# A streaming encoder layer: bias in 64-row products, block-diagonal sample keys, first loads in one order

**Profile.** One profiled execution on the slowest core, in us unless ns is written; L12 is line 12 of the kernel. 1 busy time (PEld: TensorE's weight loads), 2 busy tenths in 40 slices (PEclk: granted clock), 3 DMA queues, 4 the chain that ended last, 5 costly groups with the idle time before them and its releaser, 6 DMA issues.

```text
span 997.8 us, 31969 instructions; the slowest of 8 cores (985.9 to 997.8 us)
## 1 busy us (share of the span) xinstructions
PE 893.2 (90%) x11880; PEld 624.7 (63%) x11880; DVE 666.7 (67%) x1265; ACT 576.9 (58%) x1155; POOL 278.2 (28%) x431
## 2 busy tenths in 40 slices
PE   1676989999499999999999999999999999999772
PEld 1554765766377666677767767667676766665441
DVE  2477867677276777767777767768676776677442
ACT  3244546666266656666666665756566667656432
POOL 2435412323022222222222222222122222222122
PEclk9788999999799999999999999999999999999887
DMA  9779926775856666756766675665767676556951
GB/s 272 250 245 303 241 52 137 126 138 114 132 115 100 119 145 107 122 114 110 124 114 111 115 126 118 122 118 123 126 119 122 124 119 125 131 122 94 151 98 54
DMA packets 272106, 134.65 MB, mean 135 GB/s; under 512 B 253264, under 2 KB 257744, under 8 KB 268752
## 3 DMA queue, kind: packets, MB, share of 16 engines
q1 hardware_dynamic: 265184, 119.94, 60.9%
q0 software_dynamic: 5904, 6.36, 5.0%
q10 hardware_dynamic: 864, 6.29, 1.9%
HBM read 57.61 MB, written 19.94 MB: 78 GB/s over the span
## 4 chain that ended last, share of the span: by engine, by line
PE 65%; DMA 15%; DVE 7%; issue 4%; SPq 3%; ACT 3%; POOL 1%; DVEq 0%; ACTq 0%; POOLq 0%
PE bk L570 26%; PE bk L664 10%; PE bk L565 7%; DMA PT<-Pe 7%; PE bk L651 5%; PE bk L654 4%; PE scores L601 3%; PE pv L631 3%; DMA late<-rel 3%; PE scores L608 3%; PE bk L674 2%; DMA KC<-wa 2%; SPq L1173 2%; DMA late<-late 1%; DVE nm L953 1%
## 5 line engine op out<-in xcount | busy, mean ns | idle before, releaser
L570 PE MATMUL bk<-xsT,Win 128*128 128x128 bf16 x6336 | 387.6, 222 | 16.9 <-DVE xsT L867 8.4
L570 PEld LDWEIGHTS bk<-xsT,Win 128*128 128x128 bf16 x6336 | 364.9, 99 | 26.7 <-issue 20.0
L786 ACT ACTIVATE Pe<-scores,nm 128x640 bf16<-128x640 f32 (+5 forms) x264 | 197.6, 753 | 105.0 <-DVE nm L953 104.2
L953 DVE TENSOR_REDUCE nm<-scores 128x1 f32<-128x640 f32 (+5 forms) x264 | 193.8, 772 | 55.8 <-PE scores L608 42.6
L664 PE MATMUL bk<-Wg,late 128*128 128x512 bf16 x528 | 130.2, 391 | 12.9 <-DMA late<-late 11.6
L565 PE MATMUL bk<-Win,xsT 128*128 128x512 bf16 x528 | 124.2, 383 | 3.0 <-ACT Win L709 1.6
L1092 POOL TENSOR_TENSOR xr<-xr,gt 128x512 f32<-128x512 f32 x66 | 84.5, 1281 | 116.2 <-DVE gt L997 115.3
L985 DVE SCALAR_TENSOR_TENSOR xr<-bk,st,xr 128x512 f32<-128x512 f32 x66 | 49.2, 749 | 69.3 <-PE bk L654 69.3
L664 PEld LDWEIGHTS bk<-Wg,late 128*128 128x128 bf16 x528 | 50.0, 100 | 69.9 <-issue 19.7
L1059 POOL TENSOR_TENSOR st<-st,cst 128x1 f32<-128x1 f32 x99 | 28.6, 289 | 220.4 <-ACT late L792 136.1
L565 PEld LDWEIGHTS bk<-Win,xsT 128*128 128x128 bf16 x528 | 49.0, 98 | 55.0 <-issue 5.5
(11 more groups left out here) (124 smaller groups left out, 1068.1 us busy)
## 6 DMA issues: line engine op xcount, KB each, us to landing
xr<-xa SPq DMA_DIRECT2D x33, 512.0 KB, 4.4
ya<-xr SPq DMA_DIRECT2D x33, 512.0 KB, 3.1
Wg<-wa SPq DMA_DIRECT2D x6, 1024.0 KB, 15.0
KC<-wa SPq DMA_DIRECT2D x5, 1024.0 KB, 7.2
PT<-Pe SPq DMA_TRANSPOSE x264, 3.2
Wout<-wa SPq DMA_DIRECT2D x4, 1024.0 KB, 15.6
VC<-wa SPq DMA_DIRECT2D x4, 1024.0 KB, 7.5
pT<-pa POOLq DMA_DIRECT2D x33, 64.0 KB, 2.9
```

Of the source, the lines that this page charges most:

```text
L570: i = T_.matmul(bank[:, 128 * j:128 * j + 128], lhsT=Win[:, d, f:f + 128], rhs=X[:, d, :], start=(d == 0), stop=(d == 7), skip_group_check ...
L786: S_.activation(out=Pe[:, j % 2, e, lo:hi], in_=scores_ps[:, e, lo:hi], func=AF.Exp, bias=nm[:, n % 2, h:h + 1], accum_out=su[:, n % 2, h: ...
L953: V_.tensor_reduce(out=nm[:, n % 2, h:h + 1], in_=scores_ps[:, e, keys_from(n):keys_to(n)], axis=mybir.AxisListType.X, op=ALU.max, negate= ...
```

**Timings so far.**

| what | value |
|---|---|
| time, 3 runs | median 1000.23 us (998.28 to 1052.38) |
| profiled execution | 998.8 us, span of its slowest core (core 1) 997.8 us |
| spans of the 8 cores | 985.9 to 997.8 us, mean granted clock 0.964 to 0.971 |
| busy share of the span | PE 90%, DVE 67%, ACT 58%, POOL 28% |
| PE busy, 0 to 130 us | 81.7 of 130 us (sum of nine stretches) |
| PE busy, 400 to 600 us | 197.75 of 200 us, granted clock 1.00 |
| PE busy, 900 to 998 us | 66.3 of 98 us (sum of seven stretches) |
| DMA share, 30:40, 40:50, 50:60, 60:80, 80:100 us | 0.89, 0.47, 0.51, 0.99, 1.05 |
| chain of waits, by engine | PE 65%, DMA 15%, DVE 7%, issue 4%, SP's queue 3%, ACT 3% |

**Computes.**

```python
h, bg, cg, zc, q, k, v, za = project_in(rmsnorm(x, norm_in), w_in)     # 1024 -> 8 x 512
u = cg * h
yc = bg * short_conv(u_ext, conv_w, S) * silu(zc)                       # 3 taps
# own chunk of 64 frames + 8 chunks before it; the sample streams: 512 cached keys + their own 32
s = einsum('...qhd,...khd->...hqk', q, k) * HEAD_DIM ** -0.5 + rel_bias[:, clip(rel, -128, 128) + 128]
ya = einsum('...hqk,...khd->...qhd', softmax(s), v) * silu(za)          # 8 heads of 64
x = x + concatenate([rmsnorm(yc), rmsnorm(ya)]) @ w_out
x = x + sigmoid(rmsnorm(x) @ w_gate) * (p @ w_proj)
y = rmsnorm(x)
```

**Patch.** Six things change. (1) SP alone issues the first loads, in the order small, x0, L0, L1, x1, x2, L2, x3, L3, rel, L4, L5 (L is a chunk of weights; ACT issued the first six chunks before), and POOL waits for the small constants only where it reads them. (2) The bias table holds the two heads of a pair in the two halves of the partitions, with value and rest side by side: its input is 128x768 instead of 128x1536, DVE's preparation shrinks alike, and scores adds it in 64-row products, 16 instead of 8 for a head pair, each with 64 rows. (3) In tile 32 the scores of the new keys lie block-diagonally in columns 512 to 639, over a mask written before (mask_streams), so that the products with the new values are one 128-row product on V itself; the DMA that moved V to VN (move_values) is gone. The maximum and exponential of tile 32 go over 640 columns instead of 544. (4) The caches of keys and values are loaded in quarters, 32 DMAs instead of 8, the first half of them spread over tiles 8 to 23. (5) DMA issue order, due times and modelled lengths of the planner are new, so that every engine's order changes. (6) The plan's waits of "slack" hold only from tile 4 on.

The diff, cut to its core:

```diff
-PERIOD = 25.97
...
-THEN = {"q": -4.66, "k": -2.37, "h": 4.48, "c": 9.84, "v": 14.66, "a": 15.54, "b": 17.84, "z": 20.86, "S": 15.78, "st": 34.78, "wo": 52.38, "g": 69.22}
-SECOND, RAMP = 93.3, 32.51
+PERIOD = 25.77
...
+THEN = {"q": -2.77, "k": -3.48, "h": 2.83, "c": 12.62, "v": 12.82, "a": 20.07, "b": 20.07, "z": 18.46, "S": 15.54, "st": 35.91, "wo": 52.68, "g": 65.85}
+SECOND, RAMP = 93.1, 21.0
...
-    begin = [("x", 0, 0), ("x", 1, 0), ("x", 2, 0), ("x", 3, 0), ("rel", 0, 0)]
+    begin = [("x", 0, 0), ("L", 0, 0), ("L", 1, 0), ("x", 1, 0), ("x", 2, 0), ("L", 2, 0), ("x", 3, 0), ("L", 3, 0), ("rel", 0, 0), ("L", 4, 0), ("L", 5, 0)]
...
-    for c in range(NCHUNK):
-        work["L", c, 0] = (LOADER if c >= 6 else "ACT", 0.45, [("W", i, 0) for i in range(NW) if CHUNK_OF[i] == tenant(c)], c - 40.0, 0.0)
+    for c in range(6, NCHUNK):
+        work["L", c, 0] = (LOADER, 0.45, [("W", i, 0) for i in range(NW) if CHUNK_OF[i] == tenant(c)], c - 40.0, 0.0)
...
     for j in range(4):
         for what, unit in (("ck", "S"), ("cv", "V")):
-            follows = [(unit, SAMPLE, j - 2)] if j > 1 else [*cast_before(NW), ("P", 8, "q")]
-            work[what, 0, j] = ("POOL", LENGTH[what], follows, due_times(SAMPLE)[unit, SAMPLE, 0] - 40 if j < 2 else due_times(SAMPLE)[unit, SAMPLE, j - 2] + 3, 0.0)
+            for s in range(4):
+                if j > 1:
+                    work[what, s, j] = ("POOL", LENGTH[what], [(unit, SAMPLE, j - 2)], due_times(SAMPLE)[unit, SAMPLE, j - 2] + 3, 0.0)
+                else:
+                    i = 8 * j + 4 * (what == "cv") + s
+                    work[what, s, j] = ("POOL", LENGTH[what], [*cast_before(NW), ("P", 8 + i, "b")], due_times(9 + i)["P", 9 + i, "q"], 0.0)
...
@@ -576,22 +574,26 @@
                 PE.wait_ge(s_q, n + 1)
                 PE.wait_ge(s_k, n + 1)
                 PE.wait_ge(s_exp, 2 * (4 * n + j))
+                if n in (0, SAMPLE):
+                    PE.wait_ge(s_mask, 2 if n else 1)
                 if n == 0:
-                    PE.wait_ge(s_mask, 1)
                     PE.wait_ge(s_tab2, 3)
                     PE.wait_ge(s_g32, 3)
                 Q = QT[:, n % XT, j, :]
                 if n == SAMPLE:
-                    PE.wait_ge(s_ck[j % 2], 16 * (j // 2 + 1))
+                    PE.wait_ge(s_ck[j % 2], 64 * (j // 2 + 1))
                     own = 128 * (n % RING)
                     for s in range(4):
                         for e in range(2):
                             q = Q[64 * e:64 * e + 64, 32 * s:32 * s + 32]
                             T_.matmul(scores_ps[32 * s:32 * s + 32, e, 0:512], lhsT=q, rhs=KC[64 * e:64 * e + 64, j % 2, 512 * s:512 * s + 512], start=True, stop=False, skip_group_check=True, tile_position=(64 * e, 32 * s))
-                            T_.matmul(scores_ps[32 * s:32 * s + 32, e, 512:544], lhsT=q, rhs=KT[64 * e:64 * e + 64, j, own + 32 * s:own + 32 * s + 32], start=True, stop=False, skip_group_check=True, tile_position=(64 * e, 32 * s))
-                    for e in range(2):
-                        T_.matmul(scores_ps[:, e, 384:512], lhsT=pick[:], rhs=T[:, 2 * j + e, 0:128], start=False, stop=True, skip_group_check=True)
-                        i = T_.matmul(scores_ps[:, e, 512:544], lhsT=pick[:], rhs=T[:, 2 * j + e, 128:160], start=False, stop=True, skip_group_check=True)
+                            T_.matmul(scores_ps[32 * s:32 * s + 32, e, 512 + 32 * s:544 + 32 * s], lhsT=q, rhs=KT[64 * e:64 * e + 64, j, own + 32 * s:own + 32 * s + 32], start=True, stop=False, skip_group_check=True, tile_position=(64 * e, 32 * s))
+                    for w in range(2):
+                        for s in range(4):
+                            for e in range(2):
+                                r = slice(64 * e, 64 * e + 64)
+                                T_.matmul(scores_ps[32 * s:32 * s + 32, e, 384:512], lhsT=pick[r, 32 * s:32 * s + 32], rhs=T[r, j, w, 0:128], start=False, stop=(w == 1), skip_group_check=True, tile_position=(64 * e, 32 * s))
+                                i = T_.matmul(scores_ps[32 * s:32 * s + 32, e, 512 + 32 * s:544 + 32 * s], lhsT=pick[r, 32 * s:32 * s + 32], rhs=T[r, j, w, 128:160], start=False, stop=(w == 1), skip_group_check=True, tile_position=(64 * e, 32 * s))
...
-                    for e in range(2):
+                    for w in range(2):
                         for p, a, b in ((0, 384, 512), (64, 512, 640), (0, 512, 576), (64, 448, 512)):
-                            if a >= keys_from(n):
-                                t = a - 384 - p
-                                i = T_.matmul(scores_ps[p:p + 64, e, a:b], lhsT=both[:], rhs=T[:, 2 * j + e, t:t + b - a], start=False, stop=True, skip_group_check=True, tile_position=(0, p))
+                            for e in range(2):
+                                if a >= keys_from(n):
+                                    t, r = a - 384 - p, slice(64 * e, 64 * e + 64)
+                                    i = T_.matmul(scores_ps[p:p + 64, e, a:b], lhsT=both[r], rhs=T[r, j, w, t:t + b - a], start=False, stop=(w == 1), skip_group_check=True, tile_position=(64 * e, p))
                 i.then_inc(s_S, 1)
...
-                    PE.wait_ge(s_cv[j % 2], 16 * (j // 2 + 1))
-                    PE.wait_ge(s_vn, 64)
+                    PE.wait_ge(s_cv[j % 2], 64 * (j // 2 + 1))
...
-                        for s in range(4):
-                            i = T_.matmul(pv_ps[32 * s:32 * s + 32, c:c + 64], lhsT=PT[0:32, j % 2, e, 4, 32 * s:32 * s + 32], rhs=VN[:, s, c:c + 64],
-                                          start=False, stop=True, skip_group_check=True, tile_position=(0, 32 * s))
+                        i = T_.matmul(pv_ps[:, c:c + 64], lhsT=PT[:, j % 2, e, 4, :], rhs=V[:, n % RING, c:c + 64], start=False, stop=True, skip_group_check=True)
...
-                lo, hi = keys_from(n), keys_to(n)
+                lo = keys_from(n)
                 ACT.wait_ge(s_max, 8 * n + h + 1)
                 ACT.wait_ge(s_PT[j % 2], 32 * ((4 * n + j) // 2))
                 ACT.wait_ge(s_cst, 2)
-                S_.activation(out=Pe[:, j % 2, e, lo:hi], in_=scores_ps[:, e, lo:hi], func=AF.Exp, bias=nm[:, n % 2, h:h + 1],
+                S_.activation(out=Pe[:, j % 2, e, lo:640], in_=scores_ps[:, e, lo:640], func=AF.Exp, bias=nm[:, n % 2, h:h + 1],
                               accum_out=su[:, n % 2, h:h + 1]).then_inc(s_exp, 1)
...
+            def mask_streams():
+
+                DVE.wait_ge(s_exp, 8 * SAMPLE)
+                V_.memset(scores_ps[:, :, 512:640], MASK).then_inc(s_mask, 1)
+
             def bias_table():
 
                 DVE.wait_ge(s_tab, 16)
-                for h in range(8):
-                    i = V_.tensor_scalar(out=rst[:, h, :], in0=rst[:, h, :], scalar1=sml[:, 132 + h:133 + h], scalar2=None, op0=ALU.subtract)
+                for j in range(4):
+                    i = V_.tensor_scalar(out=rst[:, j, :], in0=rst[:, j, :], scalar1=sml[:, 132 + j:133 + j], scalar2=None, op0=ALU.subtract)
                 i.then_inc(s_tab2, 1)
                 DVE.wait_ge(s_tab2, 1)
-                V_.tensor_copy(out=T[:], in_=rst).then_inc(s_tab2, 1)
+                V_.tensor_copy(out=T[:, :, 0, :], in_=rst).then_inc(s_tab2, 1)
                 DVE.wait_ge(s_tab2, 2)
-                V_.tensor_tensor(out=T[64:128], in0=rst[64:128], in1=T[64:128], op=ALU.subtract).then_inc(s_tab2, 1)
+                V_.tensor_tensor(out=T[:, :, 1, :], in0=rst, in1=T[:, :, 0, :], op=ALU.subtract).then_inc(s_tab2, 1)
 
...
-            def cache_keys(j):
+            def cache_keys(s, j):
+
                 wait_weights(POOL, NW)
                 if j >= 2:
                     POOL.wait_ge(s_S, 4 * SAMPLE + j - 1)
-                G_.dma_start(out=KC[:, j % 2, :], in_=ck[j]).then_inc(s_ck[j % 2], 16)
-
-            def cache_values(j):
+                G_.dma_start(out=KC[:, j % 2, 512 * s:512 * s + 512], in_=ck[j, :, 512 * s:512 * s + 512]).then_inc(s_ck[j % 2], 16)
+
+            def cache_values(s, j):
                 wait_weights(POOL, NW)
                 if j >= 2:
                     POOL.wait_ge(s_PV, 4 * SAMPLE + j - 1)
-                G_.dma_start(out=VC[:, j % 2, :], in_=cv[j]).then_inc(s_cv[j % 2], 16)
+                G_.dma_start(out=VC[:, j % 2, 512 * s:512 * s + 512], in_=cv[j, :, 512 * s:512 * s + 512]).then_inc(s_cv[j % 2], 16)
...
-            POOL.wait_ge(s_small, 16)
...
         def sp_program():
             def load_x(n):
                 k = n % XS
                 SP.wait_ge(s_out[k], 16 * (n // XS))
-                Y_.dma_start(out=xr[:, k, :], in_=xa[128 * n:128 * n + 128, :]).then_inc(s_x[k], 16)
                 if n == 0:
                     Y_.dma_start(out=sml[:], in_=small).then_inc(s_small, 16)
+                Y_.dma_start(out=xr[:, k, :], in_=xa[128 * n:128 * n + 128, :]).then_inc(s_x[k], 16)
...
-            def move_values(n):
-
-                SP.wait_ge(s_v, n + 1)
-                SP.wait_ge(s_P["z"], n - 1)
```

(65 more changed lines are left out.)

19 lines of the change are left out of this document (7 added, 12 removed), and 4 rows, old and new, of the table LENGTH.

**After the run.** Run time went down by 3.0%.

The changed kernel takes 966.92 us (median of 4 runs, 965.12 to 974.04), beside 999.25 us for the kernel before. The ratio is 0.9695, with a 95% interval of 0.9632 to 0.9758: about 30 us less. The profiled execution took 967.74 us, the span of its slowest core 966.7 us.

What follows compares the result with a forecast made beforehand. PE's work was taken to bound the steady stretch, transfers and engines in series the start and end. 1000 - 5 (start) - 8 (steady) - 4 (end) = 983 us, between 970 and 996 us.

Steps and rivals of the forecast that it cites:

- Start: First 130 us: halved bias table in one ordered queue lands some 10 us earlier; weights still arrive, so 5 us gained.
- Steady products: Steady stretch: 64-row bias products run side by side, 0.06 us less per pair, times 132 pairs, 8 us gained.
- Caches: Cache loads in quarters: they move under busy PE and give nothing.
- End: Last 98 us: the 7.10 us wait for moved values goes, transposes stay, wider exponentials and mask added; 4 us gained.
- The rival that was named: Small 64-row products bound by their own issue, weights' arrival keeps the start: 996 us; chance of within 2% was 0.59.

**Why the kernel became faster, and where the prediction failed.**

Forecast were 983 us with a range of 970 to 996; measured were 966.92 us beside 999.25 (ratio 0.9695, 95% interval 0.9632 to 0.9758). The direction was right, the size was half of what came, and the time lay outside the range. The main cause of the gain is the order of the first loads: with the old order put back the changed kernel lost 19 us (ratio 0.9884), as PE stood idle 20 us longer before tile 8's scores. After it come the form of the bias products, 11.5 us with full-height products put back (0.9810), and the due times, 8 us with the old ones put back (0.9772). These losses add up to more than the gain, so the parts depend on each other: the new first loads alone gave the kernel before only 4 us (0.9959), which its interval does not set apart from none.

In what follows "tile n's scores" are the start of DVE's first maximum of tile n's scores, on the median of the eight cores.

- **Start, forecast 5 us.** This step failed. The prediction took the chain's 29.44 us for the bias table as what held the start, let the halved table land 10 us earlier, and kept 5 us of it because 25 MB of weights still had to arrive. The table was not what held it by itself. With the halved table but the old order of the first loads DVE waited 2.8 us for it instead of 10.0, and tile 0's scores still came at 51.1 us, beside 50.6 in the kernel before and 34.6 in the changed one; with the new order but the full-size table DVE did not wait for it at all, and they came at 45.7. Nor was the weights' arrival at a limit: in the kernel before the DMA share was 0.47 and 0.51 from 40 to 60 us (core 1). A loading place is free only when its chunk has been cast, and the queue that issues the chunks waited 33.2 us for ACT's casts and 12.0 for DVE's in the first 62 us (core 1). With the small constants and the first weights ahead these waits were 20.4 and 7.0 us, and the share was 1.06 and 0.94 (core 0). The input weights were ready at 68.2 us instead of 80.3, and tile 4's scores came 12.9 us earlier. I had the half share among my numbers and did not ask what kept it low.
- **Steady products, forecast 8 us.** That half-height products run side by side was right; that the time would come from this was wrong. The bias products took 0.28 us for 0.29. What went was a turn of the array from 64-row to 128-row work: 0.126 us from the last key product to the first bias product against 0.025 us when both have 64 rows. With the small gain of the products themselves it is 0.12 us a pair, 0.12 x 128 = 15 us of PE's time, twice the 0.06 us that I took. Putting the full-height products back cost 11.5 us. I had read the 0.37 us from the first key product to the first bias product as the key products' own cost, though 0.10 us of it was the turn.
- **Caches, forecast nothing.** The step "move under busy PE and give nothing" was wrong for the kernel before: four loads of 1 MB, issued within 2 us near 243 us, held two transposes for 14 us and PE for 11. Loaded in quarters, with nothing else changed, they made the kernel before 8.6 us faster (0.9914). In the changed kernel the sum came out as forecast, but by luck: with whole loads it took the same time (0.9688), since quarters saved 12.6 us at tiles 4 to 8 and cost 9.8 us in short waits from tile 8 to 28. This is also why the stretch from tile 8's to tile 28's scores got longer, 532.8 us for 528.2, although PE had 7 us less work in it.
- **End, forecast 4 us.** From tile 31's scores to the last store 6.2 us went. The wait for the moved values did go, but by itself that gave 2.3 us in that stretch and nothing measurable in the time (1.0038); other waits took more than half of its place. The rest goes with the due times: with the old ones the stretch was 5.8 us longer. I gave the due times no term at all.

The rival that was named (bound by issue, weights' arrival keeps the start: 996 us) did not come about in either half: 16 products needed no more time than 8, and the input weights were ready 12 us earlier.

What is open: how the rest of the start's gain divides between the halved table, the later wait of POOL for the small constants and the slack freed for tiles 0 to 3, and how much of the 19 us is the loads and how much the order of work that the planner made anew for them. The kernel before with the halved table alone was not run. With the new loads alone tile 0's scores came at 45.7 us, with everything but the due times at 40.9, with everything at 34.6; the due times' 6.3 us of this were no longer there at tile 4.

**What to carry to other kernels.**

Look at the time between products of different heights, not only at their durations: where a small product stands between two groups of another tiling, giving it the form of a neighbour saves a turn, even if it takes twice as many products. A dip in the DMA share while weights are still due says that their queue waits for something: look in its waits for what frees the places, and order the first loads by who waits for them. The longest wait on the chain need not be the one to shorten: here, with the old order of the loads, the wait for the table could shrink from 10.0 to 2.8 us and tile 0's scores came no earlier. A large prefetch is not free because it is early: look for transposes and small transfers issued just behind it, and test splitting it both ways, as the split can cost as much in short waits as it saves in one.

**What the hardware showed that I had not expected.**

- Going from 64x64 to 128x64 products (rows x columns) cost 0.10 us over going from 64x64 to 64x64, on all eight cores of each kernel. Each of these last products had 64 columns. Going from 128x64 to 128x128 as well as from 64x64 to 128x128 took 0.125 and 0.122 us from start to start, and going from 128x128 to 64x64 took 0.149 us after a product of 128 columns. Sixteen products in four quarters started in 0.154 us, eight of twice the height in 0.171 us.
- Four 1 MB loads with a cast, issued by POOL, stretched two issues of transposes by SP over 14.03 us; in the changed kernel 99 gaps of PE, of 0.3 to 2.8 us, began within 12 us of the 128 early quarter loads of the eight cores, 61 of them 3.5 to 5.5 us after the issue. The Trainium skill's page DMA: Bandwidth & Descriptors, section Queues, rings and completion order, says that each engine takes turns between the queue rows that have work, packet by packet. No run here shows the packets' turns.
- The quarter loads cost 5.0 us more idle of PE from tile 8's to tile 28's scores in the kernel before (6.0 beside 1.0 with whole loads) and 8.5 us more in the changed kernel (12.6 beside 4.1). Why the changed kernel pays more is not shown.
